# Query and gate groups of a retention head in alternating pairs

### What is the reference?

```python
h = rmsnorm(x, norm1_g[l]) * (1.0 + sc1) + sh1
proj = h @ w_in[l]                       # columns [pool | q | k | v | g]
qh = rotary(to_heads(q)) * (dh ** -0.5)
kh = rotary(to_heads(k))
vh = to_heads(v)
ret = ret_f + ret_b                      # a forward and a backward scan over chunks
ret = ret * lax.rsqrt(jnp.mean(ret * ret, axis=-1, keepdims=True) + EPS)
ret_out = jax.nn.silu(g) * ret
mixed = jnp.concatenate([pool_out, ret_out], axis=-1) @ w_out[l]
x = x + g1 * mixed
...
ffn = (jax.nn.silu(h2 @ w_gate[l]) * (h2 @ w_up[l])) @ w_down[l]
```

### What was edited?

Query and gate groups of a head become one producer: four query groups, then two gate groups and two query groups in turn, until both are through. The rate of rounds is 0.8125 over all sixteen groups. The gate slab must therefore be there after four query groups instead of after eight. The load of the next head's value slab, which used to be issued after the query groups, is issued when the query groups run out, with two gate groups left. The three slots of the input slabs are taken strictly in turn, and the first key slab is requested together with the first value slab instead of with the last pooling slab.

```diff
-    ring_in = Ring([W0, W1, A0, W0,
-                    W1, A0, W0, A0,
-                    W1, W0, A0, W0,
+    ring_in = Ring([W0, W1, A0, W1,
+                    A0, W0, W1, A0,
+                    W0, W1, A0, W0,
                     W1, A0, W0, W1,
                     A0, W0, W1, A0])
...
-    def alternate(ga, gb):
-        live = [ga, gb]
+    def alternate(ga, gb, lead=0, on_first=None):
+        for _ in range(lead):
+            next(ga)
+            yield
+        live = [gb, ga] if lead else [ga, gb]
         while live:
             for g in list(live):
                 for _ in range(2):
                     try:
                         next(g)
                     except StopIteration:
                         live.remove(g)
+                        if on_first is not None and len(live) == 1:
+                            on_first()
                         break
                     yield
...
-    prefetch_in(5)
+    prefetch_in(4)
...
         bc = bchain(h)
         prefetch_in(pos + 5)
-        run_producer(rope_steps(("q", h), qT, B_qR, B_qT), bc, 1.0)
-        prefetch_in(pos + 6)
         ocons = outs(h)
-        run_producer(g_steps(h), chain_gens(bc, ocons), 0.625)
+        run_producer(alternate(rope_steps(("q", h), qT, B_qR, B_qT), g_steps(h), 4, lambda p_=pos: prefetch_in(p_ + 6)), chain_gens(bc, ocons), 0.8125)
         pos += 4
```

### What does the profiler show before the change?

One profiled execution on the slowest core, in us unless ns is written; L12 is line 12 of the kernel. 1 busy time (PEld: TensorE's weight loads), 2 busy tenths in 40 slices (PEclk: granted clock), 3 DMA queues, 4 the chain that ended last, 5 costly groups with the idle time before them and its releaser, 6 DMA issues.

```text
span 3071.3 us, 39620 instructions; the slowest of 8 cores (3063.2 to 3071.3 us)
## 1 busy us (share of the span) xinstructions
PE 2907.2 (95%) x15184; PEld 1439.9 (47%) x15184; DVE 825.7 (27%) x1498; ACT 656.6 (21%) x1276; POOL 139.7 (5%) x251
## 2 busy tenths in 40 slices
PE   4668899999999999999999999999999999999997
PEld 3334556565655444444444444444444444444443
DVE  1353544444446554000000000000000011221212
ACT  2633235353435433000000000000010000000000
POOL 0001000000000000000000000000000000000010
PEclk8889999999999999999999999999999999999999
DMA  9566486646265579656353353453531484959582
GB/s 187 175 120 120 100 147 116 130 91 132 60 119 170 180 229 202 124 102 107 72 92 77 74 98 76 75 102 67 86 79 48 162 274 160 326 173 315 176 257 107
DMA packets 82346, 422.97 MB, mean 138 GB/s; under 512 B 10000, under 2 KB 18320, under 8 KB 40976
## 3 DMA queue, kind: packets, MB, share of 16 engines
q0 software_dynamic: 35792, 244.86, 39.6%
q1 hardware_dynamic: 46368, 175.58, 17.1%
HBM read 499.57 MB, written 96.47 MB: 194 GB/s over the span
## 4 chain that ended last, share of the span: by engine, by line
PE 82%; DVE 7%; DMA 3%; issue 3%; ACT 2%; another core or an unknown queue 2%; DVEq 0%; SPq 0%; ACTq 0%; POOL 0%; POOLq 0%
PE ps L1289 40%; PE ps L1395 19%; PE ps L629 11%; PE ps L1121 3%; PE ps L742 3%; PE ps L350 2%; PE ps L1406 1%; DMA arena<-x 1%; DMA arena<-cs 1%; DVE arena L1175 1%; DVE arena L661 1%; PE ps L866 1%; DMA arena<-wsc 1%; PE ps L801 1%
## 5 line engine op out<-in xcount | busy, mean ns | idle before, releaser
L1289 PE MATMUL ps<-arena 128*128 128x512 bf16 x5632 | 1218.8, 379 | 0.9 <-ACT arena L382 0.9
L1289 PEld LDWEIGHTS ps<-arena 128*128 128x128 bf16 x5632 | 549.6, 98 | 663.0 <-issue 2.9
L1395 PE MATMUL ps<-arena 128*128 128x512 bf16 x2640 | 570.0, 379 | 0.0
L629 PE MATMUL ps<-arena 128*128 128x512 bf16 x2048 | 477.8, 389 | 20.6 <-ACT arena L477 16.6
L1295 DVE TENSOR_TENSOR arena<-ps,arena 128x512 bf16<-128x512 f32 x176 | 121.7, 691 | 1111.2 <-PE ps L1289 1098.5
L1395 PEld LDWEIGHTS ps<-arena 128*128 128x128 bf16 x2640 | 258.3, 98 | 311.5
L1293 ACT ACTIVATE arena<-ps 128x512 f32<-128x512 f32 x176 | 105.1, 597 | 1074.7 <-PE ps L1289 1074.0
L629 PEld LDWEIGHTS ps<-arena 128*128 128x128 bf16 x2048 | 199.5, 100 | 252.4 <-issue 46.5
L1121 PE MATMUL ps<-arena 128*128 128x512 bf16 x1024 | 229.7, 381 | 0.8 <-DMA arena<-wsc 0.8
L1349 DVE TENSOR_TENSOR arena<-ps,arena 128x512 f32<-128x512 f32 x64 | 43.9, 686 | 416.6 <-PE ps L1395 401.8
L1353 ACT ACTIVATE arena<-arena 128x512 bf16<-128x512 f32 x64 | 40.3, 630 | 533.7 <-DVE arena L1351 531.5
(11 more groups left out here) (110 smaller groups left out, 1509.1 us busy)
## 6 DMA issues: line engine op xcount, KB each, us to landing
arena<-wsc POOLq DMA_DIRECT2D x83, 1024.0 KB, 6.8
arena<-w_ada POOLq DMA_DIRECT2D x48, 1024.0 KB, 11.9
arena<-x SPq DMA_DIRECT2D x32, 1024.0 KB, 10.2
arena<-w_gate POOLq DMA_DIRECT2D x22, 1024.0 KB, 11.2
arena<-w_up POOLq DMA_DIRECT2D x22, 1024.0 KB, 14.7
actd<-arena SPq DMA_DIRECT2D x88, 256.0 KB, 4.5
arena<-w_in POOLq DMA_DIRECT2D x20, 1024.0 KB, 16.4
wsc<-w_down POOLq DMA_DIRECT2D x20, 1024.0 KB, 21.3
```

The costliest lines, as they stand in the source:

```text
L629: ins = e.matmul(PS[bank][:, :], lhsT=slab[:, kc, fc * 128:(fc + 1) * 128], rhs=hT[:, kc, tt * 512:(tt + 1) * 512], start=(kc == 0), stop= ...
L1289: ins = e.matmul(PS[bank][:, :].rearrange("p (a b) -> p a b", b=128), lhsT=slab[:, kc, jj * 128:(jj + 1) * 128], rhs=h2T[tt][:, :, kc, :], ...
L1395: ins = e.matmul(PS[bo + m][:, :], lhsT=chv[:, a, m * 128:(m + 1) * 128], rhs=slab[:, a, :], start=(j == 0), stop=(j == NFC - 1))
```

### What were the times without the change?

| what | value |
|---|---|
| median time of three runs | 3073.96 us (3073.89 to 3074.12) |
| the profiled execution's own time | 3072.88 us |
| its span on the slowest core | 3071.3 us |
| TensorE matmuls busy | 2907.2 us, 95% |
| VectorE busy | 825.7 us, 27% |
| ScalarE busy | 656.6 us, 21% |
| input projection groups (L629), busy | 477.8 us |
| chain that ended last, share of TensorE | 82% |
| load of a `w_in` slab, median from issue to landing | 16.4 us |

### What was predicted before the run?

The prediction took TensorE to bound the kernel where the change acts. With arithmetic unchanged, up to 2.4 us of waits to win and slabs expected in time, it summed a 0 to 2 us gain from 3073.96 to 3073 us, range 3068 to 3078.

### What happened to the run time?

Change in run time: -0.18%.

The change makes the kernel slightly faster: the ratio to the kernel before is 0.9982, with a 95% interval of 0.9974 to 0.999. On the 3073.96 us of before that is 5.5 us less (3.1 to 8.0 us). The median over all twenty runs was 3070.88 us beside 3077.47 us for twenty of the kernel before.

The account below looks back on a forecast made before the run.

Parts of the forecast that it names:

- 0 to 2 us had been summed up: Whole kernel: the forecast's summed gain of 0 to 2 us from 3073.96 us.
- The term that was mis-sized: State matmuls' wait for VectorE's state update, 560 to 1180 us: TensorE can win at most 2.4 us over six waits.
- premise that TensorE is busy throughout where the change acts: Head 1: matmuls fill 36.98 of 37.50 us in the query stage and 34.70 of 34.70 us in the gate stage.
- The slabs came in time, as predicted: Head 1's gate slab: needed at 571.4 us, landing at 565.3 us; next value slab: about 26 us against 20.6 us landing.
- the first key slab would be there when it was wanted: First key slab: loads at about 249 us, wanted only past 298 us, against 16.6 us of landing.

### Why was the prediction right in the range and wrong in the reason?

The forecast was 3073 us, within 0.2% of the kernel before, in a range of 3068 to 3078 us. The measured ratio of 0.9982 (0.9974 to 0.999) gives 3068.4 us: within 0.2% and just inside the range, but a gain of 5.5 us where 0 to 2 us had been summed up. That it lies inside is luck: the forecast left out a gain of 8.3 us and a loss of 3.9 us, and they cancel in part. With the mixing of groups alone, without the new slot order and the later key request, the measured ratio was 0.9962 (0.9923 to 1.0002), whose middle is 3062.3 us and below the range.

**The main cause.** In head 0 the kernel before stopped for a late rotary table (cosines and sines): 0.5 MB that took 20.0 us to land, VectorE idle for 8.9 us, TensorE for 5.3 us behind it, and then a group of matmuls at 4.64 instead of 3.62 us. With four query groups first and gate groups between the others, the table's use comes two groups later, and the stop is gone although that table still takes 17.5 us and the next one 21.1 us: the stretch from the end of head 0's value groups to the end of head 1's fell from 159.8 to 151.5 us. With the mixing alone, and the slots and requests of before, it was 151.4 us on every core. With the old order of groups, and the next key slab and the conversion of an output slab from float32 to bf16 put off so that they do not load beside the table, the tables landed within 6.1 us on the six cores compared, and the stretch was 152.4 us. So without the late table the old order gains 7.4 of the 8.3 us; where the other 0.9 us come from is not shown.

**The term that was mis-sized.** The prediction put what TensorE could win at 2.4 us, the wait of the state matmuls for VectorE's state update from 560 to 1180 us. The same wait from 385 to 560 us, in head 0, was 6.2 us, with a granted clock of 0.72 over the 7 us behind it on top. The window began one head too late, and heads 1 to 3 were taken for all four. The profile's name for the cause, VectorE's state update, was also only the last link; what VectorE itself waited for was a transfer. That a rotation had waited for the tables for 12.2 us over three times could be read in the trace of before. The prediction's premise that TensorE is busy throughout where the change acts was read in head 1, where it holds (36.98 of 37.50 us); in head 0's stretch TensorE was idle for 6.86 of 159.70 us.

**The slabs came in time, as predicted.** The forecast asked whether the gate slab, now needed after four query groups, and the next value slab would be late. No wait of TensorE for an input slab shows after the change. In head 1, on the slowest core, the gate slab took 17.4 us where 13.0 us had been reckoned with, but it went out 3.1 us before the stage and landed 3.1 us ahead of the first gate group; the margin is small.

**The cost that was missed.** The prediction checked that the first key slab would be there when it was wanted, which held, and not whom its load would meet. Requested at the same moment as the first value slab, it ran against the stores of the pooling result. On the slowest core these took up to 16.7 us, ScalarE waited 9.7 us for one, TensorE 3.5 us. The stretch from the end of the third pooling slab's groups to the end of the fourth's took 53.0 us instead of 49.1 us in the mean. With the value slab requested some 25 us after the key slab, and all else as in the change, it was 49.5 us; with the two 7.1 us apart, in the old order of groups, 49.7 us; with the mixing alone, 49.1 us. About half of head 0's gain was given back here.

**Heads 1 to 3** gained 1.1 us in the change, and 2.0 us with the mixing alone (370.5 against 372.5 us), near the 0 to 2 us of the forecast: where TensorE is busy nearly throughout, reordering has little to win.

**How the transfers meet.** Of the four heads only head 0 has a conversion of an output slab queued at the start of its query groups, behind the gate slab and the next key slab. There the table of the fifth query group took 19.2 to 20.9 us on the eight cores, and at most 4.7 us with the key slab and the conversion put off. In head 1, where two slabs load at the same point without a conversion, the slowest table took 9.0 to 14.6 us and VectorE waited at most 2.3 us for one. That points at the conversion as a large part, but no run takes it away alone. The Trainium skill, in "DMA: Bandwidth & Descriptors" (Queues, rings and completion order), says that each DMA engine goes round-robin between the queues that have work for it, packet by packet. No run here settles it: on core 1 the table landed 1.0 us ahead of the conversion, which had been issued 9.0 us before it on the other queue, on core 0 some 2.6 us behind it, and no row shows the packets.

### What carries over to other kernels?

When a stretch is repeated, read the waits of every repetition: other traffic can run beside one of them, as the conversion did here in head 0. Follow a wait past the engine that it names: a busy-looking VectorE chain may hide one late 0.5 MB transfer. Work that does not need the transfer, put in front of its use, was then worth as much here (151.4 us) as making it land sooner (152.4 us). When a load is moved, check not only whether it comes in time but what small stores or tables are in flight at its new moment; moving one of two requests for slabs of 1 MB by some 25 us brought the stretch from 53.0 back to 49.5 us, against 49.1 us before the change.

### What did the runs show of the hardware?

Bulk traffic delays a small transfer: in head 0 a 0.5 MB table took 3.8 to 4.7 us when the gate slab was in its last 0.7 to 2.9 us, 4.0 to 6.1 us when one 1 MB `w_ada` slab was issued at the same moment, and 19.2 to 20.9 us beside two input slabs and a conversion from HBM to HBM. The slowest store of the pooling result took 4.3 to 11.1 us on the eight cores before, 12.3 to 17.4 us with the two slab loads at one moment, and 4.4 to 10.8 us with the loads some 25 us apart.

A stop costs more than its idle time. Windows of the kernel before around head 0's stop (granted clock in the third column from the right):

```profile
419.00:425.00 6.00, 0.81 (x6) 0.52 (x4) 2.04 (x3) 0.00 (x0) 0.00 (x0) 0.76 0.60 99
425.00:432.00 7.00, 6.55 (x33) 3.32 (x34) 5.31 (x9) 3.21 (x5) 0.00 (x0) 0.72 0.87 226
```

and of the changed kernel at the same time, which did not stop:

```profile
419.00:425.00 6.00, 5.95 (x30) 2.87 (x29) 1.35 (x3) 3.54 (x6) 0.00 (x0) 1.00 0.90 111
425.00:432.00 7.00, 7.00 (x45) 3.75 (x44) 3.88 (x6) 1.95 (x3) 0.00 (x0) 1.00 0.73 132
```

After 5.3 us in which TensorE waited the granted clock was 0.72 over the next 7 us, a mix of 1.2 and 2.4 GHz. Over the whole stretch of head 0 the same 1042 matmuls took 1.95 us more in the kernel before (152.84 us, core 1) than with the mixing alone (150.89 us, core 0), on top of 6.35 us more of idle time. The Trainium skill, in "TensorE: Matmul & The Clock Gate" (What's actually happening), says that the default state is the throttled one and that activity releases it. The rows agree: the granted clock was 1.00 from 413 to 419 us with TensorE busy for all 6.00 us, 0.72 after the stop, and 1.00 again from 432 to 440 us with TensorE busy throughout.
